# Seven block products in place of eight for the dilated input projections, and one output projection at the end

## What was changed

The projection of two blocks of weights by two sequences is a 2 x 2 block product (two halves of the 1024 inputs, two blocks of weights, two sequences). It is now formed by Strassen's scheme (Winograd's form) with seven block products of 4 k-tiles in place of eight. GpSimd forms four sums of weight quarters for each pair of blocks; four sums of token quarters are formed once at the start. VectorE combines the products with sums from PSUM into SBUF, and some products accumulate onto each other in a bank. Low parts are divided anew between VectorE and GpSimd. The gated rows of each head are stored to DRAM; after the last head they are loaded together with all the output weights, in eight groups, into the buffers of the tokens and weights, and one output projection accumulates over the eight heads in PSUM. The buffer of X holds queries, keys and probabilities meanwhile, so the input rows are loaded a second time for the residual sum.

```diff
+PAIRS = (("q0", "k0"), ("q1", "k1"), ("q2", "k2"), ("v2", "gate"), ("v0", "v1"))
+BLOCKS = ["q0", "k0", "v0", "q1", "k1", "v1", "q2", "k2", "v2", "gate"]
+PRODUCTS = ("p1", "p6", "p2", "p7", "p5", "p4", "p3")
+PRODUCTS_FIRST = ("p1", "p2", "p6", "p7", "p5", "p4", "p3")
+WEIGHT_OF = {"p1": "a11", "p6": "s2", "p2": "a12", "p7": "s3", "p5": "s1", "p4": "a22", "p3": "s4"}
+PRODUCT_OF = {w: p for p, w in WEIGHT_OF.items()}
+LOW = {w: n for n, w in enumerate(("a11", "s2", "a12", "s3", "s1", "a22", "s4"))}
...
+TOKENS = ("b11", "t2", "b21", "t3", "t1", "t4", "b22")
...
+def pair_steps(r, order):
+    w, extra = r + 1, beside(r)
+    own = {
+        "p1": [("snap", r), ("hi", r, "s3"), ("lo", r, "s3"), ("lo", r, "s1"), ("lo", r, "a22"),
+               ("load", w, "a11"), ("load", w, "a22")],
+        "p6": [("sum", r, "u2"), ("load", w, "a21")],
+        "p2": [("c11", r), ("load", w, "a12"), ("hi", w, "a11")],
+        "p7": [("sum", r, "u3"), ("mix", w, "s3"), ("hi", r, "s4"), ("lo", r, "s4")],
+        "p5": [("sum", r, "c22"), ("hi", w, "a12"), ("mix", w, "s1"), ("hi", w, "s1"), ("mix", w, "s2"), ("hi", w, "s2"),
+               ("take", r, "c22")],
+        "p4": [("sum", r, "c21"), ("take", r, "c21"), ("hi", w, "a22"), ("lo", w, "a11")],
+        "p3": [("mix", w, "s4"), ("sum", r, "c12"), ("lo", w, "s2"), ("lo", w, "a12"), ("take", r, "c12")],
+    }
+    out = []
+    for p in order:
+        out += [("product", r, p)] + own[p] + extra[p]
+    return out
+
+
+def first_pair():
+
...
+TAIL = [("late",), ("turn", 0, 0), ("turn", 0, 1), ("weigh", 0, 0), ("turn", 0, 2), ("weigh", 0, 1), ("turn", 0, 3),
+        ("weigh", 0, 2), ("turn", 1, 0), ("part", 0), ("weigh", 0, 3), ("gated", 0), ("own", 0), ("turn", 1, 1),
+        ("part", 1), ("weigh", 1, 0), ("turn", 1, 2), ("weigh", 1, 1), ("turn", 1, 3), ("part", 2), ("weigh", 1, 2),
+        ("weigh", 1, 3), ("gated", 1), ("own", 1), ("back",), ("rest", 0), ("rest", 1), ("square", 0), ("rest", 2)]
+for t_tail in range(3, 2 * NT):
+    TAIL += [("part", t_tail), ("rest", t_tail)]
+    if t_tail % 2:
...
-        raw = sb("raw", [P, 2, KT * P])
-        w = [sb(f"w{s}", [P, 2, KT * P], F32R) for s in "hl"]
-        raw_out = sb("raw_out", [P, D])
-        w_out = [sb(f"w_out{s}", [P, D], F32R) for s in "hl"]
...
+        low, w_low = (over(f"w_low{n}", at["w_low"], [P, 7, KH * P], dt) for n, dt in (("", F32R), ("_raw", F32)))
+        w_high = sb("w_high", [P, 6, KH * P], F32R)
+        w_late = sb("w_late", [P, KH * P])
...
+            def load(h, r, q):
+                m, half = QUARTER[q]
+                if not (is_first(h) and r == 0):
+                    if q == "a22":
+                        sp.wait_ge(w_split["a22"], pair_no(h, r))
+                    else:
+                        p = PRODUCT_OF["s2" if q == "a21" else q]
+                        sp.wait_ge(product_done, product_no(h, r - 1, p) + 1)
+                at_head = h + r // NPAIR
+                src = io["a_w_in"][bass.ds(at_head, 1), BLOCKS.index(PAIRS[r % NPAIR][m]), :,
+                                   half * KH * P:(half + 1) * KH * P]
+                sp.dma_start(raw(q), src.rearrange("o p c -> (o p) c")).then_inc(raw_loaded[q], 16)
...
+                    elif s[0] == "gated":
+                        b = s[1]
+                        sp.wait_ge(y_ready, h * 2 - 1 + b)
+                        dst = io["y_heads"][bass.ds(h - 1, 1), b].rearrange("o p c -> (o p) c")
...
+            sp.wait_ge(y_stored, 2 * (A_HEADS - 1) * 16)
+            for u in range(GROUPS):
+                if u < 7:
+                    sp.wait_ge(product_done, product_no(A_HEADS - 1, NPAIR - 1, PRODUCTS[u]) + 1)
+                width = group_width(u)
+                if u < 4:
+                    src = io["a_w_out"][2 * u:2 * u + 2]
+                else:
+                    b, at = (u - 4) // 2, 4 * (u % 2)
+                    src = io["y_heads"][at:at + width // S, b]
+                n = src.shape[0]
+                dst = group_raw(u, width).rearrange("p (h c) -> p h c", h=n)
+                sp.dma_start(dst, src.rearrange("h p c -> p h c")).then_inc(group_loaded[u], 16)
+                if u == 5:
+                    sp.wait_ge(sum_taken, A_HEADS * SUMS_OF_HEAD)
+                    for i in range(QT):
+                        load_rows(sp, io, X, x_loaded, i)
+            sp.wait_ge(turned, turn_no(A_HEADS, ("turn", 1, 3)) + 1)
+            for i in range(QT, NT):
+                load_rows(sp, io, X, x_loaded, i)
 
...
+            def mix(h, r, w):
+
+                n = pair_no(h, r)
+                start = is_first(h) and r == 0
+                if w == "s3":
+                    pool.wait_ge(raw_loaded["a11"], 16 * (n + 1))
+                    pool.wait_ge(raw_loaded["a21"], 16 * (n + 1))
+                elif w == "s1":
+                    pool.wait_ge(raw_loaded["a22"], 16 * (n + 1))
+                elif w == "s4":
+                    pool.wait_ge(raw_loaded["a12"], 16 * (n + 1))
+                if w in ("s2", "s4"):
+                    pool.wait_ge(mixed, 4 * n + SUMS_OF_WEIGHTS.index(w))
+                elif not start:
+                    pool.wait_ge(product_done, product_no(h, r - 1, PRODUCT_OF[w]) + 1)
+                if w == "s4" and not start:
+                    pool.wait_ge(product_done, product_no(h, r - 1, "p3") + 1)
+                one, two, op = {"s3": ("a11", "a21", ALU.subtract), "s1": ("a21", "a22", ALU.add),
+                                "s2": ("s1", "a11", ALU.subtract), "s4": ("a12", "s2", ALU.subtract)}[w]
+                pool.tensor_tensor(raw(w), raw(one), raw(two), op).then_inc(mixed, 1)
...
+            def split(h, r, w):
+                pool.wait_ge(w_hi[w], pair_no(h, r) + 1)
+                if w == "s1":
+                    pool.wait_ge(mixed, 4 * pair_no(h, r) + 3)
+                pool.tensor_tensor(weight(LO, w), raw(w), weight(HI, w), ALU.subtract).then_inc(w_split[w], 1)
...
+            def take(h, r, c):
+                which, b = OUTPUTS[c]
+                src = {"c22": part3, "c21": part1, "c12": part2}[c][:, :]
+                pool.wait_ge(qk_hi, high_no(h, r, c) + 1)
+                hi, lo = qk[HI][:, which, b, :], qk[LO][:, which, b, :]
+                if r == 0 and c == "c12":
+                    hi, _ = block_major(hi, src)
+                    lo, src = block_major(lo, src)
+                pool.tensor_tensor(lo, src, hi, ALU.subtract).then_inc(qk_lo, 1)
...
+            def sum_rows(n, j):
+
+                def rows(half, b):
+                    return X[:, b * QT + j, half * HALF:(half + 1) * HALF]
+
+                out = row_sums[:, n, j, :]
+                one, two, op = ((row_sums[:, 1, j, :], rows(0, 0), ALU.add), (rows(1, 1), rows(0, 1), ALU.subtract),
+                                (rows(0, 1), rows(0, 0), ALU.subtract),
+                                (rows(1, 0), row_sums[:, 0, j, :], ALU.subtract))[n]
+                pool.tensor_tensor(out, one, two, op).then_inc(row_sum, 1)
+
...
+            def split_group(u):
+                width = group_width(u)
+                pool.wait_ge(group_hi, u + 1)
+                pool.tensor_tensor(group(u, LO, width), group_raw(u, width), group(u, HI, width),
+                                   ALU.subtract).then_inc(group_split[0], 1)
...
+            def combine(h, r, c):
+                p = {"u2": "p6", "u3": "p7", "c22": "p5", "c21": "p4", "c12": "p3"}[c]
+                dve.wait_ge(product_done, product_no(h, r, p) + 1)
...
+                    dst, ps, add = part2, y_ps, part1
+                elif c == "u3":
+                    dst, ps, add = part3, y_ps, part1
+                elif c == "c22":
+                    dve.wait_ge(combined, combined_no(h, r, "u3") + 1)
+                    dst, ps, add = part3, z_ps, part3
+                elif c == "c21":
+                    dst, ps, add = part1, y_ps, part1
+                else:
+                    dve.wait_ge(combined, combined_no(h, r, "u2") + 1)
+                    dst, ps, add = part2, z_ps, part2
+                dst, ps, add = dst[:, :], ps[:, :], add[:, :]
...
+            def product(h, r, p):
+                w, o, ps = WEIGHT_OF[p], TOKENS_OF[p], PS_OF[p]
+                n = pair_no(h, r)
+                start = is_first(h) and r == 0
+                pe.wait_ge(w_split[w], n + 1)
+
+                if p == "p1":
+                    if not start:
+                        pe.wait_ge(first_taken, n)
+                elif p == "p2":
+                    pe.wait_ge(snapped, n + 1)
+                elif p == "p6":
+                    if not start:
+                        pe.wait_ge(combined, combined_no(h, r - 1, "c21") + 1)
+                elif p == "p7":
+                    pe.wait_ge(combined, combined_no(h, r, "u2") + 1)
+                elif p == "p4":
+                    pe.wait_ge(combined, combined_no(h, r, "u3") + 1)
+                elif p == "p5":
+                    if not start:
```

(107 more changed lines are left out.)

1068 lines of the change are left out of this document (558 added, 510 removed).

## The computation

```python
def dilated_mixer(h, w_in, w_out):            # h: (B, 512, 1024), after rms_norm
    proj = h @ w_in                           # w_in: 1024 x (10 * 1024)
    for g, (window, dil) in enumerate(((128, 1), (512, 4), (2048, 16))):
        q, k, v = three slices of proj        # 8 heads of 128
        o, lse = dilated_window_attention(q, k, v, slopes[g], window, dil)
    wts = softmax(stack(lses), axis=0)
    o = sum(wts * outs)                       # over the three dilations
    y = o * silu(gate)                        # gate: the tenth slice of proj
    return y @ w_out                          # w_out: 1024 x 1024; added to x
```

## Baseline

| | before |
|---|---|
| time, median of three | 1771.73 us |
| span of the profiled execution | 1771.4 us |
| TensorE matmul busy | 1721.8 us (97%), 8720 instructions |
| VectorE busy | 1100.5 us (62%) |
| ScalarE busy | 723.5 us (41%) |
| GpSimd busy | 425.0 us (24%) |
| projection matmuls (L771) | 3840, about 390 ns each, overlapping |
| HBM read, written | 71.77 MB, 4.19 MB |

### Its profile

How to read it: one execution, slowest core, us unless ns; L and a number is a source line. 1 busy time by engine, 2 the same in 40 slices (tenths; PEclk the granted TensorE clock), 3 DMA queues, 4 the chain that set the end, 5 groups by cost and what they waited for, 6 DMA issues and landing times. The chain is left out here.

```text
span 1771.4 us, 24680 instructions
## 1 busy us (share of the span) xinstructions
PE 1721.8 (97%) x8720; PEld 1454.7 (82%) x8720; DVE 1100.5 (62%) x1967; ACT 723.5 (41%) x1465; POOL 425.0 (24%) x331
## 2 busy tenths in 40 slices
PE   6999999999999999999999999989998999999995
PEld 5888888888888888888888888779886788888884
DVE  5444545545456446355355445663898888988988
ACT  5222322312313222232232232252316877777775
POOL 1002002002002000100200200121215877777772
PEclk9999999999999999999999999989999999999998
DMA  4121012111112111111111111020100000000002
GB/s 166 37 71 48 25 36 72 37 36 62 34 36 71 36 36 50 45 36 59 47 35 34 62 36 36 1 89 27 66 0 22 28 27 27 27 27 21 6 13 113
DMA packets 23241, 76.75 MB, mean 43 GB/s; under 512 B 3088, under 2 KB 3216, under 8 KB 22928
## 3 DMA queue, kind: packets, MB, share of 16 engines
q1 hardware_dynamic: 23184, 75.98, 12.8%
HBM read 71.77 MB, written 4.19 MB: 43 GB/s over the span
## 5 line engine op out<-in xcount | busy, mean ns | idle before, releaser
L771 PE MATMUL bankA<-hTh,wh 128*128 128x512 f32 x1280 | 506.6, 396 | 1.1 <-DVE hTl L509 1.1
L771 PE MATMUL bankA<-hTl,wh 128*128 128x512 f32 x1280 | 499.4, 390 | 0.0
L771 PE MATMUL bankA<-hTh,wl 128*128 128x512 f32 x1280 | 499.4, 390 | 0.0
L307 POOL TENSOR_TENSOR prob<-prob,wt_blk 128x1024 f32<-128x1024 f32 x16 | 43.9, 2746 | 1039.5 <-DVE wt_blk L654 1039.5
L771 PEld LDWEIGHTS bankA<-hTh,wh 128*128 128x128 f32 x1280 | 240.9, 188 | 51.7 <-issue 4.6
L771 PEld LDWEIGHTS bankA<-hTh,wl 128*128 128x128 f32 x1280 | 240.6, 188 | 50.8
L771 PEld LDWEIGHTS bankA<-hTl,wh 128*128 128x128 f32 x1280 | 241.2, 188 | 46.3
L559 DVE TENSOR_TENSOR qk<-bankA,qk 128x512 fp32r<-128x512 f32 x96 | 66.3, 691 | 330.0 <-ACT qk L373 329.3
L373 ACT ACTIVATE qk<-bankA 128x512 fp32r<-128x512 f32 x96 | 57.2, 596 | 411.3 <-PE bankA L771 346.4
L535 DVE TENSOR_TENSOR wl<-raw,wh 128x1024 fp32r<-128x1024 f32 x78 | 98.8, 1266 | 33.7 <-ACT wh L343 31.7
L1646 POOL TENSOR_TENSOR probb<-probb,inv 128x512 f32<-128x512 f32 x96 | 100.6, 1048 | 41.3 <-DVE inv L1828 35.1
(11 more groups left out here) (237 smaller groups left out, 3461.6 us busy)
## 6 DMA issues: line engine op xcount, KB each, us to landing
raw<-a_w_in SPq DMA_DIRECT2D x80, 512.0 KB, 3.3
bias<-alibi SPq DMA_DIRECT2D x8, 512.0 KB, 4.5
raw_out<-a_w_out SPq DMA_DIRECT2D x8, 512.0 KB, 5.3
gateT<-b_w_gate SPq DMA_DIRECT2D x8, 512.0 KB, 4.0
raw_o<-b_w_out SPq DMA_DIRECT2D x16, 256.0 KB, 2.6
raw_q<-b_w_q SPq DMA_DIRECT2D x8, 384.0 KB, 3.8
X<-x_prompt SPq DMA_DIRECT2D x4, 512.0 KB, 5.2
X<-x_sample SPq DMA_DIRECT2D x4, 512.0 KB, 8.7
```

The source lines that it names most:

```text
L771: ins = pe.matmul(proj_ps[b][:, :], w[a][:, slot, k * P:(k + 1) * P], hT[c][:, k, b * S:(b + 1) * S], start=(i == 0), stop=(i == last))
```

## Timing with the edit

New time over old: 1.0439, so slower.

The kernel after the change takes 1849.65 us (median of four, 1845.17 to 1856.53) where the kernel before takes 1771.8 us: a ratio of 1.0439, 95% interval 1.0416 to 1.0462. It is 4.4% slower, outside the predicted range and on the other side. The profiled execution has a span of 1843.3 us.

What follows compares the result with a forecast made beforehand. TensorE was taken to set the pace wherever the change acts: 1771.7 - 110 (fewer matmuls) + 12 (late chains) + 11 (start) + 7 (end) = 1692 us; predicted 1691 us, 80% range 1668 to 1718.

Steps and rivals of the forecast that it cites:

- Both fit, and each sum has another block product to hide behind: In a 131 us head, GpSimd's some 60 us and VectorE's 75 us fit; each sum hides behind 12 matmuls, 2.7 us.
- late chains: In each head, chains that run late were charged 1.5 us, 12 us in all.
- the window called one head: Profile window of the kernel before, taken as a whole head: TensorE busy 149.00 of 149.00 us, VectorE 77.02, GpSimd 9.47.
- The price of 0.69 us for VectorE's sums: Per head VectorE gets 25 combining adds of about 0.69 us each, yet stays near 75 us.
- GpSimd's own price: Per head about 20 weight sums, 20 splits and 9 low parts near 1.05 us each, some 60 us.
- Slack: The output projection keeps its 384 matmuls and only moves from the heads to the end.
- The start: Before the third product: 28 token turns in place of 16, 8 row sums on GpSimd (8 x 1.05 us); charged 11 us.
- The tail: At the end, 8 groups loaded and split and residual rows again, mostly hidden; charged 7 us.
- The saving: Projection matmuls fall from 480 to 420 a head; 480 over eight heads at 0.229 us take off 110 us.
- The strongest way to the slower side: Load-mix-split chain on GpSimd and ScalarE exceeds a pair's time; 40 pairs wait over 3 us each: 1785 us; no separate chance.
- The slower side: Whole kernel slower by over 0.2%: chance 0.05.

## Afterwards

### Why the prediction was wrong

**The cause of the outcome.** The seven products did save what was forecast, and the time went into waits of TensorE for VectorE. A head repeated every 134.1 us where the counts of matmuls give 116.3: 12.0 us of that were waits, most of them at the same places of every head (the kernel before has none), and an estimated 3.4 to 4 us a granted clock of 0.97 in place of 1.00 that follows such waits. VectorE, only 60% busy, was late at these places for two reasons that overlap. GpSimd's stream of weight sums and low parts holds up VectorE's instructions whose operands are all in SBUF, where they meet: on average low parts of weights took 949 ns where 683 is their own time, copies of 32 x 4 numbers 294 where 160 is, a tensor_scalar 1464 where 428 is. And strings of such instructions stood ahead of sums that were due within one block product (2.7 us). With GpSimd's weight sums and low parts cut from 512 columns to 16, and no instruction moved, the kernel took 1763.6 us in place of 1849.7, with waits of 5.0 us a head and the clock at 1.00. With the work in another order, the small copies on ScalarE and the splits behind the last head on VectorE alone (8.7 us by themselves), but GpSimd's work whole, it took 1767.1. With both it took 1714.1, at 118.4 us a head: 136 us less, where the two alone gave 86 and 83. How much of GpSimd's part is its slowing of VectorE, and how much its own time ahead of VectorE's low parts, is not shown.

**"Both fit, and each sum has another block product to hide behind": the step that failed.** The prediction compared busy shares with the length of a head (GpSimd 60 us and VectorE 75 us of 131) and charged 1.5 us a head for late chains. It measured 17.8. A share says nothing about when an in-order engine comes to a given instruction: the third sum of the second pair stood behind a wait of 1.9 us for ScalarE and 16 copies that took 4.9 us together, and came 3.1 us late with VectorE idle for two fifths of the head. Moving those copies behind the sums of the pair gave 24.7 us. The shares were read too low as well: the window called one head was 149 us long where a head is 141.04, the 11 us that leave the head with the output projection were not taken off, and VectorE measured 81 us a head for 75. Against the 116.3 us that the counts give, VectorE at 81 and GpSimd at 72 are 70% and 62%, and not 57% and 46% of 131.

**It took each engine's durations as its own.** The price of 0.69 us for VectorE's sums held (688 ns, out of PSUM). No price was put on the meeting of the two engines on SBUF. The kernel before showed it seldom, for GpSimd was busy there 9.5 us of 141, but it did: two low parts of weights that met GpSimd took 2.90 and 2.93 us where the others took 1.23. GpSimd's own price was too low as well: 1.05 us came from a multiplication by a broadcast column, and a sum of two full operands takes 1.29 us, so it was busy 72 us a head and not 60.

**Slack was counted as free.** In the kernel before a head held 48 matmuls of the output projection, 11 us, that waited for nothing of the same head. Moved to the end they cost the same there, but they no longer stand between a product and its deadline. No kernel put them back, so what their absence costs is argued and not measured. That a head had slack to lose is shown by the kernel before itself: with 44 multiplications a head on GpSimd that nothing waits for, some of its VectorE instructions were slowed in the same way (1032 ns for 692), and its heads stayed at 141.2 us. That the waits of the changed kernel were true gaps is shown by 32 matmuls a head that compute nothing, 58 us of work in all, put in front of the three longest: the kernel became 18 us faster, with the clock at 1.00.

**The start was mis-sized.** It was charged 11 us, for more token turns and for eight row sums on GpSimd at 1.05 us each. Up to the end of head 0 the kernel lost 39.5 us against the counts; a head like the others loses 17.8 of them, so the start costs about 22. A wait of 8.3 us before the second product (for a low part that stands behind the scaling of the sample's rows on VectorE) and a granted clock of 0.89 over the first 60 us are in it, and the eight row sums took 13.9 us (26.60 to 40.5) and not 8.4. No kernel changed the start by itself, so its parts are read and not tested.

**The tail was mis-sized.** The loading and splitting behind the last head was charged 7 us and measured 21, which is two waits of TensorE, 14.2 and 7.2 us. The loads were in time; the splits were not. A group of 2048 columns took 6.6 us on VectorE while GpSimd split another, and 2.29 us when VectorE did all eight alone, between the attention steps, which shortened the stretch by 12 us. Putting the attention steps first and leaving the splits on both engines only turned the wait of 14 us at one place into one of 20 at the next.

**What was right.** The saving (0.229 us a matmul, 110 us in all) stands: with GpSimd's work cut, the order mended and the copies on ScalarE a head is 2 us over it. The second stage did not move (+0.9 us). The strongest way to the slower side, as the prediction put it, had GpSimd and ScalarE too slow from load to low part for one pair, over 3 us at every pair; the loss was of that size (3.6 us a pair), but mostly by VectorE's lateness; its direct waits for GpSimd were 8.7 of 72.1 us in six heads. Its sum was wrong too: 40 pairs at 3 us with the start and the end give 1800 us (1771.7 - 110 + 120 + 18), not 1785. The slower side was given 5%.

### What to carry to other kernels

Work that moves to GpSimd is not free for VectorE if both then touch SBUF: before the move, look in the old trace for the longest of a group beside its median, and count which of VectorE's instructions have all operands in SBUF (small copies above all: 1.2 us each for 0.16 in the worst place), try them on ScalarE, and split large tiles on one engine alone. When a scheme adds deadlines to an in-order engine, list for each what stands ahead of it and until when TensorE has other work; a busy share of 60% proves nothing. And matmuls that wait for nothing may be worth keeping in a loop with short deadlines: 32 a head that filled the gaps cost nothing here and saved the drops of the clock.

### What the runs showed of the hardware that was not expected

- Four VectorE copies of 32 x 4 numbers took 4.84 us in the midst of GpSimd's sums, 1.2 us each; alone they take 0.16. On ScalarE they took 0.204 us beside the same GpSimd stream. The Trainium skill, page "SBUF — State Buffer", section "Who interferes with whom", says that whoever issues first holds the shared pair for the whole instruction while the other is blocked, and that ScalarE never waits on anyone; by that rule, the trace agrees in both.
- VectorE's reciprocal of 512 columns in SBUF took 3353 to 3354 ns in every kernel whose rows were read, and its reductions over 1024 columns 1220 ns, whatever GpSimd did.
- Two engines splitting 2048 columns each at the same time took 6.5 to 6.6 us, one after the other on VectorE 2.29 us each: the two at once were slower than VectorE doing both (4.6 us).
- With waits of 12.0 us a head, none over 3.1, the mean granted clock of the loop was 0.97; with waits of 4.9 to 5.2 us a head it was 1.00, in three different kernels.
- 58 us of matmuls that compute nothing, put where TensorE waited, made the kernel 18 us faster.
